# Norms of the later tiles between the short convolution's blocks, and GpSimd on part of one block of the long convolution

### What is the reference?

```python
hn = rms_norm(h, norm_mix_g[l])                     # h: 16 meta tokens + 512 tokens, 1024 wide
proj = hn @ w_in[l]
xv, bg, cg, ga, gg = jnp.split(proj, splits, axis=-1)   # five parts of 512 channels
y_sc = bg * causal_depthwise_conv(cg * xv, sc_conv_w)   # 3 taps
u = causal_depthwise_conv(ga * sigmoid(gg), cf_conv_w) + cf_conv_b   # 31 taps
y_cf = silu(layer_norm(u, cf_ln_g, cf_ln_b))
y = concat([rms_norm(y_sc, out_norm_g_sc), rms_norm(y_cf, out_norm_g_cf)])
h = h + y @ w_out[l]
...                                                 # routing, experts, second block
```

### Which lines change?

The later tiles' weights for the projections are loaded ahead of the later tiles' tokens. The norms of tiles 1 to 3 move behind the four long blocks and stand between the blocks of the short convolution, on all engines. The second long block has taps 1 to 10 on VectorE; GpSimd makes taps 11 to 30 as a product and a sum each (`shared_taps`), with the three later rates between its taps, and VectorE adds its sum at the end. The two parts of TensorE's product `rest_in(0, ...)` move behind the sums for the mean and for the variance.

```diff
@@ -62,6 +62,7 @@
 
 
 TILE0_TOKENS, REST = 144, 384
+SHARED = 11
 FIRST_LOADS = ([(("cf", 0), "pair", 6)] + [(("cf", 1 + i), "raw", i) for i in range(3)] + [(("sc", i), "pair", i) for i in range(4)]
                + [(("bg", i), "pair", 4 + i) for i in range(2)]
                + [(("wout", k), "pair", i) for i, k in enumerate((0, 2, 1, 3))])
@@ -380,7 +381,7 @@
         wq0_in, wq1_in = sem("first_head_landed"), sem("second_head_landed")
         x_in = [sem(f"x{i}_in") for i in range(NT)]
         stored = sem("stored")
-        v_step, s_step = sem("vector_step"), sem("scalar_step")
+        v_step, s_step, p_step, p_taps = sem("vector_step"), sem("scalar_step"), sem("pool_tap"), sem("pool_taps_summed")
         n_sq, n_ms, n_rs, n_row = sem("norm_squared"), sem("norm_mean"), sem("norm_rate"), sem("norm_row")
         padded, first_tap, taps_done = sem("padded"), sem("first_tap"), sem("conv_done")
         tmp_made, heads_kept = sem("factor_made"), sem("conv_heads_kept")
@@ -431,6 +432,7 @@
         tmp0 = [ar(f"factor0{i}", CHAIN + 12288 + 144 * i, 144) for i in range(2)]
         wide0 = [ar(f"wide0{i}", a, 512) for i, a in enumerate((CHAIN + 8192, CHAIN + 9472))]
         rstd0 = ar("rstd0", CHAIN + 9984, 128)
+        pool_sum, pool_term = (ar(f"pool_taps{i}", CHAIN + 4096 + P * i, P) for i in range(2))
         h0, sqb0 = ar("h0", S1, 1024), ar("sq0", S1 + 3072, 1024)
         hs = [ar(f"hs{i}", S1 + 1024 + 1024 * i, 1024) for i in range(2)]
         XTR = ar("xt_rest", CHAIN + 5120, 8 * REST).rearrange("p (k t) -> p k t", k=8)
@@ -628,11 +630,12 @@
             e.dma_start(idt[:], ident[0]).then_inc(const_in, 16)
             e.dma_start(colt[:], cols).then_inc(const_in, 16)
             first(0)
+            for n in range(1, 6):
+                first(n)
             for t in range(1, NT):
-                first(t)
                 e.dma_start(resid[:, t, :], x[t * P:(t + 1) * P, :]).then_inc(x_in[t], 16)
-            for n in range(4, 10):
-                first(n)
+                first(5 + t)
+            first(9)
             for dst, src in ((onest, ident[1]), (ones1, ident[2]), (trit, tri), (maskf, mask), (rowt, rows),
                              (postt, pos)):
                 e.dma_start(dst[:], src).then_inc(late_in, 16)
@@ -801,18 +804,18 @@
             tile0_in(0)
             for n in range(1, 10):
                 tile0_in(n)
-                if n < 4:
-                    row_in(n + 1)
+                if 5 < n < 9:
+                    row_in(n - 4)
             for n in (8, 9):
                 taken(e, "norm0", n)
-            rest_in(0, 0)
             e.wait_ge(late_in, 96)
             e.wait_ge(keys_in, 16)
             e.wait_ge(taps_done, 4)
             colsum("mean", 0, [YT0[:, 4 + ct, :] for ct in range(4)], P)
-            rest_in(0, 1)
+            rest_in(0, 0)
             e.wait_ge(sq_wide, 1)
             colsum("var", 0, [wide0[0][:, ct * P:(ct + 1) * P] for ct in range(4)], P)
+            rest_in(0, 1)
             e.wait_ge(y_hi, 4)
             y_out("ysc", 0, first_weights(10).rearrange("p (k n) -> p k n", k=4), lambda k: YT0[:, k, :], 0)
             e.wait_ge(sq_wide, 2)
@@ -1304,6 +1307,18 @@
                         last = vs_.n
                     yield
 
+            def shared_conv():
+
+                dst, w0, last = YT0[:, 5, :], COLS["cf"][0] + 31, 0
+                for j in range(1, SHARED):
+                    if j == 1:
+                        e.wait_ge(first_tap, 2)
+                    else:
+                        e.wait_ge(v_step, last)
+                    stt(dst, upad0[:, 1, 16 + j:16 + j + P], colt[:, w0 + j:w0 + j + 1], dst, ALU.mult, ALU.add).then_inc(v_step, vs_.up())
+                    last = vs_.n
+                    yield
+
             def factored(stage, n, dst, nth, a, b_):
 
                 o, out_ = filled(e, stage, n)
@@ -1321,9 +1336,8 @@
             mean_of(0, 1)
             tile_in(0, 16, 0)
             tile_in(1, P, 16)
-            mean_of(0, 2)
             T = TILE0_TOKENS
-            taps0 = [conv(YT0[:, 4 + ct, :], upad0, "cf", 31, ct, 16, P, ct + 1, taps_done) for ct in range(4)]
+            taps0 = [conv(YT0[:, 4 + ct, :], upad0, "cf", 31, ct, 16, P, ct + 1, taps_done) if ct != 1 else shared_conv() for ct in range(4)]
 
             def weave(n, a, b_=None):
 
@@ -1338,24 +1352,30 @@
             factored("w0", 0, upad0[:, 0, 30:30 + T], 1, 0, T)
             weave(10, 0)
             factored("w0", 1, upad0[:, 1, 30:30 + T], 2, 0, T)
-            mean_of(0, 3)
             weave(14, 0, 1)
             factored("w0", 2, upad0[:, 2, 30:30 + T], 3, 0, T)
-            mean_of(0, 4)
             weave(16, 0, 1)
             factored("w0", 3, upad0[:, 3, 30:30 + T], 4, 0, T)
+            weave(16, 1, 2)
+            mean_of(0, 2)
+            factored("w0", 4, zpad0[:, 0, 2:2 + T], 5, T, 2 * T)
+            weave(8, 1, 2)
+            mean_of(0, 3)
+            weave(8, 1, 2)
+            factored("w0", 5, zpad0[:, 1, 2:2 + T], 6, T, 2 * T)
+            weave(8, 2, 3)
+            mean_of(0, 4)
             taken(e, "w0", 3)
             e.tensor_copy(upadr[:, :, 0:30], upad0[:, :, 144:174]).then_inc(heads_kept, 1)
-            weave(16, 1, 2)
-            factored("w0", 4, zpad0[:, 0, 2:2 + T], 5, T, 2 * T)
-            weave(16, 1, 2)
-            factored("w0", 5, zpad0[:, 1, 2:2 + T], 6, T, 2 * T)
-            weave(16, 2, 3)
+            weave(8, 2, 3)
             factored("w0", 6, zpad0[:, 2, 2:2 + T], 7, T, 2 * T)
             weave(16, 2, 3)
             factored("w0", 7, zpad0[:, 3, 2:2 + T], 8, T, 2 * T)
             weave(99, 2, 3)
             weave(99, 0, 1)
+            e.wait_ge(p_taps, 1)
+            mine()
+            tt(YT0[:, 5, :], YT0[:, 5, :], pool_sum, ALU.add).then_inc(taps_done, 1)
             taken(e, "w0", 7)
             e.tensor_copy(zkept, zpad0[:, :, 144:146]).then_inc(v_step, vs_.up())
             zkept_at = vs_.n
@@ -2172,19 +2192,19 @@
             row_scaled(0)
             row_scaled(1)
             e.wait_ge(padded, 3)
+            for ct in range(4):
+                factor(ct)
+                cf_tap(ct)
             row_first(2)
-            factor(0)
-            cf_tap(0)
+            factor(4)
+            sc_tap(0)
             for i in (2, 3, 4):
                 row_scaled(i)
-                factor(i - 1)
-                cf_tap(i - 1)
                 if i < 4:
                     row_first(i + 1)
+                factor(i + 3)
+                sc_tap(i - 1)
                 rest_turned(i)
-            for ct in range(4):
-                factor(4 + ct)
-                sc_tap(ct)
             e.wait_ge(padded, 5)
             act(warm, warm, ACT.Sqrt).then_inc(s_step, ss.up())
 
@@ -2736,8 +2756,31 @@
 
 
             e.wait_ge(padded, 1)
-            for i in range(5):
+            p_made = Count()
+
+            def shared_taps(a, b_):
+
+                w0 = COLS["cf"][0] + 31
+                for j in range(a, b_):
+                    dst = pool_sum if j == SHARED else pool_term
+                    if j > SHARED + 1:
+                        e.wait_ge(p_step, p_made.n)
+                    e.tensor_scalar(dst, upad0[:, 1, 16 + j:16 + j + P], colt[:, w0 + j:w0 + j + 1], 1.0, ALU.mult, ALU.mult).then_inc(p_step, p_made.up())
+                    if j > SHARED:
+                        e.wait_ge(p_step, p_made.n)
+                        ins = e.tensor_tensor(pool_sum, pool_sum, pool_term, ALU.add)
+                        if j == 30:
+                            ins.then_inc(p_taps, 1)
+                        else:
+                            ins.then_inc(p_step, p_made.up())
+
+            for i in range(2):
                 rate(0, i, P if i else 16)
+            taken(e, "w0", 1)
+            shared_taps(SHARED, 18)
+            for i, (a, b_) in zip((2, 3, 4), ((18, 22), (22, 26), (26, 31))):
+                rate(0, i)
+                shared_taps(a, b_)
 
             def y_rate(stage, n, a, b_):
                 taken(e, stage, n)
```

### What does the profiler show before the change?

How to read it: one execution, slowest core, us unless ns; L and a number is a source line. 1 busy time by engine, 2 the same in 40 slices (tenths; PEclk the granted TensorE clock), 3 DMA queues, 4 the chain that set the end, 5 groups by cost and what they waited for, 6 DMA issues and landing times. The chain is left out here.

```text
span 2390.5 us, 29684 instructions
## 1 busy us (share of the span) xinstructions
PE 2041.0 (85%) x9896; PEld 1414.8 (59%) x9896; DVE 1768.2 (74%) x3454; ACT 1174.1 (49%) x3850; POOL 728.1 (30%) x637
## 2 busy tenths in 40 slices
PE   8899897687875568999666687799989999999999
PEld 8544442243331127874343565588459978898997
DVE  6589876766778878889899988766765646756564
ACT  4355566665565563433455554433344435444443
POOL 0134434453444443233365633433310001100000
PEclk9999998998986688999885798899989999999999
DMA  9199999999999998999999999999976544224553
GB/s 361 72 398 421 415 384 351 398 395 404 398 415 387 395 396 344 400 421 420 362 405 356 376 421 420 399 417 421 421 295 208 177 166 146 89 89 159 194 178 139
DMA packets 109767, 777.72 MB, mean 325 GB/s; under 512 B 12320, under 2 KB 13088, under 8 KB 16688
## 3 DMA queue, kind: packets, MB, share of 16 engines
q0 software_dynamic: 73728, 536.90, 55.6%
q1 hardware_dynamic: 35888, 238.93, 26.0%
HBM read 773.69 MB, written 2.10 MB: 325 GB/s over the span
## 5 line engine op out<-in xcount | busy, mean ns | idle before, releaser
L2102 ACT ACTIVATE smalls<-smalls 128x1 f32<-128x1 f32 (+1 forms) x2058 | 541.3, 287 | 716.8 <-DVE smalls L2006 698.9
L2830 POOL DMA_INDIRECT pair<-in_uv,idx x512 | 609.5, 1190 | 913.5 <-DVE resid L1265 495.8
L663 PE MATMUL bank<-pair,diag 128*64 128x512 f32 (+1 forms) x1056 | 314.2, 710 | 142.5 <-ACT diag L2102 142.2
L2006 DVE CUSTOM_DVE_ANT_0 pair<-pair,hd 128x1024 f32<-128x1024 f32 x256 | 311.7, 1221 | 148.2 <-DMA pair<-in_uv,idx 147.2
L663 PE MATMUL bank<-ft,raw 128*128 128x256 f32 x1664 | 371.1, 385 | 17.9 <-DVE ft L1259 17.9
L663 PEld LDWEIGHTS bank<-ft,raw 128*128 128x128 f32 x1664 | 321.3, 194 | 63.4 <-issue 18.4
L2006 DVE CUSTOM_DVE_ANT_0 pair<-pair,hn 128x1024 f32<-128x1024 f32 x256 | 312.2, 1220 | 56.9 <-DMA pair<-in_uv,idx 56.4
L1265 DVE SCALAR_TENSOR_TENSOR resid<-pair,smalls,resid 128x1024 f32<-128x1024 f32 x243 | 310.8, 1279 | 0.7 <-ACT smalls L2102 0.6
L1259 DVE TENSOR_TENSOR half<-raw,half 128x1024 fp32r<-128x1024 f32 (+2 forms) x184 | 212.0, 1191 | 122.7 <-ACT half L2102 121.2
L663 PEld LDWEIGHTS bank<-pair,diag 128*64 128x64 f32 (+1 forms) x1056 | 77.2, 155 | 319.3 <-ACT diag L2102 191.4
L2102 ACT ACTIVATE half<-raw 128x1024 fp32r<-128x1024 f32 (+2 forms) x184 | 179.5, 1023 | 90.9 <-PE bank L663 90.8
(11 more groups left out here) (328 smaller groups left out, 3183.1 us busy)
## 6 DMA issues: line engine op xcount, KB each, us to landing
raw<-in_wts SPq DMA_DIRECT2D x199, 1024.0 KB, 8.9
pair<-in_wts SPq DMA_DIRECT2D x11, 1024.0 KB, 16.8
pair<-in_uv,idx POOLq DMA_INDIRECT x512, 10.7
raw<-in_wts SPq DMA_DIRECT2D x10, 512.0 KB, 6.2
raw<-in_wts SPq DMA_DIRECT2D x4, 720.0 KB, 6.1
resid<-in_x SPq DMA_DIRECT2D x4, 512.0 KB, 12.0
out<-resid SPq DMA_DIRECT2D x8, 256.0 KB, 5.7
raw<-in_wts SPq DMA_DIRECT2D x2, 768.0 KB, 6.5
```

Source lines behind the costliest of these rows:

```text
L663: return e.matmul(o, a, b, start=start, stop=stop)
L2006: e.tensor_tensor_reduce(b[:, 0:1024], b[:, 0:1024], x_, 1.0, 0.0, ALU.mult, ALU.add, actv[:, i % 8:i % 8 + 1]).then_inc(dotted, 1)
L2102: return e.activation(o, i, f, **kw)
L2830: e.indirect_dma_start(pair[i % NPAIR], None, uv, bass.IndirectOffsetOnAxis(ap=idx[:, n % SLOTS, k:k + 1], axis=0)).then_inc(pairs_in[i % ...
```

### How long did it take before?

| what | value |
|---|---|
| time, median of 3 runs | 2394.14 us (2394.11 to 2395.13) |
| time of the profiled execution | 2392.49 us |
| its span in the profile | 2390.5 us |
| busy, whole span: TensorE, VectorE, ScalarE, GpSimd | 85%, 74%, 49%, 30% |
| busy, 19 to 58 us: TensorE, VectorE, ScalarE, GpSimd | 37.0, 34.3, 18.3, 1.2 of 39 us |
| busy, 58 to 70 us: TensorE, VectorE, ScalarE, GpSimd | 11.2, 7.9, 5.9, 0.0 of 12 us |
| granted TensorE clock, 0 to 90 us | 1.00 |
| ScalarE, one tile of a later norm: square, then scaling | 1.04 us, then 1.13 to 1.19 us |
| ScalarE's first square of a later tile (tile 1) | starts at 14.21 us |
| GpSimd, one rate (power of 128x1) in this stage | 0.55 to 0.59 us |

### Faster or slower?

About level: a run takes 0.32% more time than it did.

| | before | changed |
|---|---|---|
| time, median of 16 runs each | 2393.51 us (2384.29 to 2396.98) | 2398.05 us (2394.11 to 2407.35) |
| ratio, changed to before | | 1.0032, 95% interval 1.0021 to 1.0043 |
| time of the profiled execution | 2392.49 us | 2399.57 us |
| its span | 2390.5 us | 2397.5 us |

The account below looks back on a forecast made before the run. The norms' chain on ScalarE, then TensorE's last product, was to bound the stage before the layer norm's sum: 3.0 us later there plus 1.2 us for the half product, 4.2 us in all, giving 2398.3 us, range 2392.5 to 2403.5.

Parts of the forecast that it names:

- Taking 20 taps off VectorE gains nothing, because the second block no longer has taps to weave with: VectorE's long-convolution taps: 20 at 0.27 us and 80 at 0.38 make 36 us, as much as the 120 before.
- VectorE finishes near 61 us: End of VectorE's taps before the layer norm's sum: only the second and third block's earlier start is gained.
- The norms become the limit, over copies, scaling and square on ScalarE: Norms of tiles 1 to 3: squares start near 34 us instead of 14; scaling 50 us for tile 2, 58.8 for tile 3.
- The tenth product takes 3.8 us behind the last transposition, and the sum starts at 63.8: TensorE before the layer norm's sum: 58.8 + 1.1 + 3.8, near 63.8 us, 3.0 us later than 60.8.
- The half product behind the variance costs 1.2 us: TensorE between variance and output product: the moved half product of 2.75 us starts the output product 1.2 us later.
- A shift here carries to the end one for one: From VectorE's taps and the layer norm's sum through routing and gathers: any shift reaches the kernel's end in full.
- The strongest slower way: GpSimd's 39 instructions wait for each other; at 1.0 us each its sum comes near 68 us, for 2403 us.

### Why was the prediction right in direction and short in size?

The main cause of the measured outcome: the 100 taps left to VectorE took 40.7 us, where all 120 had taken 36.0, and this moved the layer norm's sum on TensorE back by 6.3 us, counted from VectorE's first gated product. Two costs meet there. The second block has no taps left on VectorE after its tenth, so most of the others run without a partner, at 0.38 us instead of 0.27; this eats the gain of the 20 taps. And GpSimd reads on-chip memory for its products and sums beside VectorE's taps, which read two tiles each; this adds 4.6 us. Without GpSimd's taps, all else as changed, the 100 took 36.1 us and the sum came 5.35 us earlier; with GpSimd writing as often but reading nothing, it was the same. With GpSimd's taps kept and other pairs of blocks woven, so that two blocks nearly always had taps left, the 100 took 33.6 us and the sum came 6.2 us earlier. So either cost taken away alone brings the sum nearly back, and the loss at the sum needs both. In the kernel before with GpSimd's taps alone added, where both meet too, the sum came 4.1 us later and the time was 1.0034 of before (1.0018 to 1.0049). In the changed kernel the slower taps then held up the norms' chain on ScalarE, and TensorE, waiting for it, made its tenth product at a lower clock.

The prediction was 2398.3 us, 4.2 us above the time known then, with 0.42 for a loss of more than 0.2% and 0.50 for one within it. The median came out at 2398.05 us, but the time of before in the same runs at 2393.51, and by the ratio the loss is 0.32%, some 7.7 us; the profiled span grew by 7.0. So the direction and most of the path were right, the size was 4.2 instead of 7 to 8 us, and the likelier side of the 0.2% was the wrong one. That 2398.3 and 2398.05 agree is luck: the two medians differ by only 4.5 us, but the ratio, the means (7.3 us) and the profiles all give 7 us or more, so the forecast loss was too small by some 3.5 us, and its sum left out the slowed taps, TensorE's clock and the table load.

- *Taking 20 taps off VectorE gains nothing, because the second block no longer has taps to weave with.* Right, and exact where GpSimd is silent: forecast 36 us for 100 taps, measured 36.1 without GpSimd's taps. Weaving other pairs, so that two blocks nearly always have taps left, brought the 100 taps to 33.6 us beside a working GpSimd and the sum to 0.1 us of where it was before.
- *VectorE finishes near 61 us.* This is the step that failed: the durations of 0.27 and 0.38 us a tap were read from a stage in which GpSimd was idle, and carried over to one in which it works. Beside its reads 13 woven taps took 0.38 us each and eight lone ones 0.46, 4.6 us more over the 100, and VectorE added GpSimd's sum only at 62.9 us.
- *The norms become the limit, over copies, scaling and square on ScalarE.* Right as a chain: tile 2's scaling ran from 50.6 to 51.8 us where 50 was forecast, tile 3's ended at 60.6 where 58.8 was. But the norms' move costs little by itself: with GpSimd's taps taken out and all 120 back on VectorE, the sum came 0.2 us later behind the first gated product than before, and the time was 1.0010 of before (0.9997 to 1.0022), which is not clear of no change. The chain costs more in the changed kernel because each tile's part of it waits for a short block from VectorE, and VectorE was slow.
- *Nothing was counted ahead of the first gated product.* This term was missing. With the squares moved away, ScalarE's table load of 1.28 us starts only when TensorE's first product is done, and the first gated product starts 1.8 us behind that product instead of 0.4, in all six traces with the norms moved: 1.3 us more.
- *The tenth product takes 3.8 us behind the last transposition, and the sum starts at 63.8.* It took 5.37 us, and the sum started at 66.8: of the 3.0 us between, 1.8 are the late scaling, which already holds the slower taps, and the rest is the clock (1.00 in this stretch before, 0.72 now), after TensorE had worked 0.44 us from 58 to 61. The clock's fall was not in the sum at all. It is not a loss that a reordering of TensorE alone takes back: in the one trace with the last transposition behind the tenth product the sum came 1.2 us earlier, but TensorE then waited 3.0 us just ahead of it, ran at 0.50, and the first gather came no earlier.
- *The half product behind the variance costs 1.2 us.* The forecast's own terms, 0.6 + 2.75 + 0.6 + 2.75 against 5.4, give 1.3, and the two sums were put at 0.6 us each without a row: they took 0.9 from start to start. So from the sum to the output product it is 6.95 us instead of 5.40, 1.5 us, and the same 1.4 to 1.5 us show in the run with the norms moved alone and not in the run with GpSimd's taps alone.
- *A shift here carries to the end one for one.* Not contradicted: 7.44 us at the first gather and 7.0 at the end of the span in the two profiles, but the stretch between scatters by 15 us over eight traces, so they agree partly by luck.
- *The strongest slower way: GpSimd's own 39 instructions at 1.0 us each, its sum near 68 us.* GpSimd did make the kernel slower, but not so: products took 404 ns and sums 455 ns in the mean, the last ended at 58.8 us, and VectorE took it up only at 62.9. It was GpSimd's reads, not its own length, that cost time.

The parts add up so, each read against the kernel before from the first gated product: the norms' new place 0.2 us and TensorE's two moved halves 1.5, the lost partner 0.8 on top of that (sum at 42.8 instead of 42.1), GpSimd's reads 5.35, of which TensorE's clock in the tenth product, 5.37 us against 3.74, is 1.6. Together 7.8, and 7.7 us were measured at the first gather. With the 1.3 us of the table load ahead of the product it is 9.0 us, inside the interval of the whole times, 5.0 to 10.3 us. The order of this split matters: with other pairs woven and GpSimd reading as in the changed kernel, the sum came at 41.97 us, where it came at 42.06 with all 120 taps on VectorE and none on GpSimd, so that there the fewer taps and GpSimd's reads cancel.

The new order of loads was not tried alone, and the traces give no sign that it costs anything: TensorE's first product ended at 16.9 and 18.5 us in the two traces with the old order and between 16.9 and 18.7 us in the six with the new one.

### What carries over to other kernels?

A chain of dependent instructions woven with another one has a price per instruction that holds only while the partner lasts: before taking work out of one of two woven chains, count whose latency it was hiding. A duration read from a stage where GpSimd rests is not the duration beside a working GpSimd; if VectorE's instructions read two tiles and GpSimd reads too, price both together. Work put behind such a chain inherits each of its delays, down to the clock of a TensorE that waits. And when work is moved away from a wait, look at what else had been done in that wait: here a table load of 1.28 us came to stand behind it.

### What did the runs show of the hardware?

- GpSimd's reads slow VectorE's two-input instructions on 128x128 by a fifth to two fifths: 13 woven taps 4.88 us instead of 3.50, eight lone ones 3.68 instead of 3.06, single ones up to 628 ns instead of 353. Memsets of GpSimd of 0.52 us each beside the same taps cost them nothing.
- A dependent 128x128 tap costs 0.38 us from start to start and an independent one 0.27, although each is shown as busy for about 0.35: the busy times overlap, and a sum of them would miss the difference.
- TensorE's granted clock fell in a stage full of products: 0.72 over 6 us after 3 us with hardly any work, 0.50 over 3 us after a single wait of 3.0 us. But with GpSimd's taps alone added to the kernel before, a wait of 3.1 us ahead of the same sum left it at 1.00, so the length of one wait does not decide it. The same ten products had 1.00 throughout in the kernel before.
- ScalarE's table load took 1.28 us. Done while TensorE still worked at the product, it cost nothing; behind the product, it delayed the first instruction that used the product by 1.3 us.
